# Cross-attention in another order of products: weighted memory rows, then value weights

## What was changed

Before, values = normalised memory x value weights, and the output of a head = probabilities x values. After, the probabilities first weigh the rows of the memory (`weigh_memory`: contraction over the 256 memory tokens, two heads at a time), and the result meets the value weights (`weigh_values`: contraction over 1,024). The memory is loaded a second time with its tokens on the partitions (`rows_raw`, 1 MB), the norm of a memory token is multiplied into its probabilities, and the gain into the weighted rows. The weight units are reordered, the keys of heads 2 and 3 (`memory_keys(4)` to `(7)`) stand behind the query projection, and `turn_y`, `turn_h` and `turn_q` (transposes) stand inside the projections.

```diff
 U_MK = 12
-U_OUT = 16
-U_MV0 = 20
-U_WQ = 22
+U_OUT = 14
+U_WQ = 18
+U_MK2 = 22
+U_MV0 = 24
 U_MV1 = 26
 U_WO = 28
 U_FF = 32
...
+RAW_JOIN = ((U_OUT + 3, 2), (U_WQ + 1, 1), (U_WQ + 2, 1), (U_FF + 4, 2), (U_FF + 6, 2))
+HI_JOIN = ((U_OUT + 2, 2), (U_FF + 2, 2))
...
-            mv_hi = sb("mv_hi", [P, MT, D], F32R, r1)
-            mv_lo = sb("mv_lo", [P, MT, D], F32R, r1)
+            rows_raw, rows_lo = split_in_place("rows_raw", [P, MT, D], r1)
+            rows_hi = sb("rows_hi", [P, MT, D], F32R, r1)
...
-                return mk_done, (KT // 2) * ((u - U_MK) // 2 + 1)
+                return mk_done, KT // 2
+            if U_MK2 <= u < U_MV0:
+                return mk_done, KT
...
-            if u == U_MV1:
-                return mv_half_done, 1
             if u < U_FF:
-                return mv_done, 2 if u < U_MV1 else 4
+                return pv_done, 1 if u < U_MV1 else 2
...
+        PM_BANK, PM_AFTER = (1, 4, 0, 1, 0, 1, 0, 1), (0, 0, 0, 2, 6, 8, 10, 12)
+        pm_parts = (mem_hi, mem_lo), (mk_hi, mk_lo)
+        def of_memory_tile(ap, m):
+            return ap.rearrange("p (i m t) -> p m i t", i=2, m=MT)[:, m, :, :]
...
-                    sp.wait_ge(mv_done, 2 * MT)
+                    sp.wait_ge(pv_done, 1)
...
-            for u in range(U_MK + 1, UNITS):
+            for u in range(U_MK + 1, U_MV0):
+                load_unit(u)
+            sp.wait_ge(s_done, 2)
+            sp.dma_start(rows_raw[:, :, :], mem_rows_in).then_inc(rows_loaded, 16)
+            for u in range(U_MV0, UNITS):
...
-            split_to(U_MK + 4)
+            split_to(U_OUT + 2)
             head_norm(1)
             mk_hi_of(2)
-            split_to(U_OUT + 1)
+            y_hi_of(0)
+            split_to(U_OUT + 3)
             mk_hi_of(3)
-            y_hi_of(0)
-            split_to(U_OUT + 2)
-            mk_hi_of(4)
+            split_to(U_OUT + 4)
             y_hi_of(1)
-            mk_hi_of(5)
-            split_to(U_OUT + 3)
-            mk_hi_of(6)
-            split_to(U_OUT + 4)
-            mk_hi_of(7)
+            split_to(U_WQ + 2)
...
-            def mv_hi_of(b, m):
-                n = 2 * b + m
-                act.wait_ge(mv_done, n + 1)
-                copy(mv_hi[:, m, b * 512:(b + 1) * 512], ps[:, n % 2, :], stat[:, 4 + m:5 + m]).then_inc(mv_hi_ready, 1)
-            split_to(U_WQ + 2)
-            mv_hi_of(0, 0)
-            for g in range(2):
-                h_hi_of(0, G_X, g)
+            h_hi_of(0, G_X, 0)
+            split_to(U_WQ + 3)
+            h_hi_of(0, G_X, 1)
             trunk_norm(0, 8).then_inc(rx_ready, 1)
-            split_to(U_WQ + 3)
-            mv_hi_of(0, 1)
-            split_to(U_MV1 + 2)
+            split_to(U_WQ + 4)
...
-                copy(a0_hi[:, b * 512:(b + 1) * 512], ps[:, P_BANK[b], :]).then_inc(p_hi_ready, 1)
+                for m in range(MT):
+                    last = copy(of_memory_tile(a0_hi[:, b * 512:(b + 1) * 512], m), of_memory_tile(ps[:, P_BANK[b], :], m),
+                                stat[:, 4 + m:5 + m])
+                last.then_inc(p_hi_ready, 1)
+            def rows_hi_of():
+                act.wait_ge(rows_loaded, 16)
+                copy(rows_hi[:, :, :], rows_raw[:, :, :]).then_inc(pm_hi_ready, 1)
+            def pm_hi_of(j):
+                act.wait_ge(pm_done, j + 1)
+                for e in range(2):
+                    kt = 2 * (j % 4) + e
+                    copy(pm_parts[j // 4][0][:, kt, :], ps[:, PM_BANK[j], e * N_MEM:(e + 1) * N_MEM],
+                         gains[:, G_MEM + kt:G_MEM + kt + 1]).then_inc(pm_hi_ready, 1)
             def o_hi_of(b):
                 act.wait_ge(o_turned, b + 1)
                 copy(a1_hi[:, b * 512:(b + 1) * 512], ps[:, OT_BANK[b], :]).then_inc(o_hi_ready, 1)
+            split_to(U_MK2 + 1)
             q_of(0)
+            split_to(U_MK2 + 2)
             q_hi_of(0)
             q_of(1)
-            split_to(U_WO + 1)
+            mk_hi_of(4)
+            q_hi_of(1)
             softmax(0)
-            q_hi_of(1)
-            split_to(U_WO + 2)
+            rows_hi_of()
+            mk_hi_of(5)
             p_hi_of(0)
-            split_to(U_WO + 3)
+            split_to(U_MV0 + 1)
+            mk_hi_of(6)
+            split_to(U_MV0 + 2)
+            mk_hi_of(7)
+            pm_hi_of(0)
             softmax(1)
-            mv_hi_of(1, 0)
+            pm_hi_of(1)
+            pm_hi_of(2)
             p_hi_of(1)
+            pm_hi_of(3)
+            split_to(U_MV1 + 2)
+            pm_hi_of(4)
+            pm_hi_of(5)
             o_hi_of(0)
-            mv_hi_of(1, 1)
+            pm_hi_of(6)
+            pm_hi_of(7)
             split_to(U_WO + 4)
-            split_to(U_FF + 1)
             o_hi_of(1)
+            split_to(U_FF + 2)
+            h_hi_of(1, G_FFN, 0)
             split_to(U_FF + 3)
-            h_hi_of(1, G_FFN, 0)
-            split_to(U_FF + 4)
             h_hi_of(1, G_FFN, 1)
...
+            def weights_low(b):
+                dve.wait_ge(p_hi_ready, b + 1)
+                c = slice(b * 512, (b + 1) * 512)
+                for m in range(MT):
+                    last = V.scalar_tensor_tensor(of_memory_tile(a0_lo[:, c], m), of_memory_tile(ps[:, P_BANK[b], :], m), stat[:, 4 + m:5 + m],
+                                                  of_memory_tile(a0_hi[:, c], m).bitcast(F32), ALU.mult, ALU.subtract)
+                last.then_inc(p_lo_ready, 1)
+            def rows_low():
+                dve.wait_ge(pm_hi_ready, 1)
+                V.tensor_tensor(rows_lo[:, :, :], rows_raw[:, :, :], rows_hi[:, :, :].bitcast(F32), ALU.subtract).then_inc(pm_lo_ready, 1)
+            def pm_low(j):
+                for e in range(2):
+                    kt = 2 * (j % 4) + e
+                    hi, lo = pm_parts[j // 4]
+                    dve.wait_ge(pm_hi_ready, 1 + 2 * j + 2)
+                    V.scalar_tensor_tensor(lo[:, kt, :], ps[:, PM_BANK[j], e * N_MEM:(e + 1) * N_MEM], gains[:, G_MEM + kt:G_MEM + kt + 1],
+                                           hi[:, kt, :].bitcast(F32), ALU.mult, ALU.subtract).then_inc(pm_lo_ready, 1)
+            lo_to(U_MK2 + 1)
+            low_of(a1_lo, a1_hi, 3, 0, q_hi_ready, q_lo_ready)
+            lo_to(U_MK2 + 2)
+            row_max(0)
+            mk_low(4)
+            low_of(a1_lo, a1_hi, 4, 1, q_hi_ready, q_lo_ready)
+            mk_low(5)
+            weights_low(0)
+            rows_low()
+            mk_low(6)
+            lo_to(U_MV0 + 1)
+            mk_low(7)
+            pm_low(0)
+            row_max(1)
+            lo_to(U_MV0 + 2)
+            pm_low(1)
+            pm_low(2)
+            pm_low(3)
+            weights_low(1)
+            lo_to(U_MV1 + 1)
+            weighted(0)
+            lo_first_half()
+            pm_low(4)
+            pm_low(5)
+            low_of(a1_lo, a1_hi, OT_BANK[0], 0, o_hi_ready, o_lo_ready)
             lo_to(U_MV1 + 2)
-            low_of(a1_lo, a1_hi, 3, 0, q_hi_ready, q_lo_ready)
-            row_max(0)
+            pm_low(6)
+            pm_low(7)
             lo_to(U_WO + 1)
-            low_of(a1_lo, a1_hi, 4, 1, q_hi_ready, q_lo_ready)
-            lo_to(U_WO + 2)
-            low_of(a0_lo, a0_hi, P_BANK[0], 0, p_hi_ready, p_lo_ready)
-            row_max(1)
-            lo_first_half()
-            weighted(0)
-            low_of(a0_lo, a0_hi, P_BANK[1], 1, p_hi_ready, p_lo_ready)
-            mv_low(1, 0)
-            low_of(a1_lo, a1_hi, OT_BANK[0], 0, o_hi_ready, o_lo_ready)
-            lo_to(U_WO + 3)
-            mv_low(1, 1)
             lo_first_half()
             weighted(1)
-            lo_to(U_FF)
+            lo_to(U_WO + 3)
             low_of(a1_lo, a1_hi, OT_BANK[1], 1, o_hi_ready, o_lo_ready)
+            lo_to(U_WO + 4)
+            add_out(1, 0, WO_BANK[0])
+            lo_first_half()
+            h_lo_of(1, G_FFN, 0)
             lo_to(U_FF + 1)
-            lo_first_half()
-            add_out(1, 0, WO_BANK[0])
+            add_out(1, 1, WO_BANK[1])
             lo_to(U_FF + 2)
-            h_lo_of(1, G_FFN, 0)
-            add_out(1, 1, WO_BANK[1])
-            lo_first_half()
             h_lo_of(1, G_FFN, 1)
...
-            memory_keys(3)
             def turn_y(g):
                 pe.wait_ge(y_ready, g + 1)
                 turn(Y_BANK[g], 0, yc[:, g * 512:(g + 1) * 512], 4).then_inc(y_turned, 1)
+            memory_keys(3, LOWER)
             turn_y(0)
-            memory_keys(4)
-            turn_y(1)
-            for o in range(5, KT):
-                memory_keys(o)
-            def both_blocks(u0, a_hi, a_lo, banks, ready, done, inside=None):
+            memory_keys(3, UPPER)
...
-            def memory_values(b, m, kts=range(KT)):
-                n, u0 = 2 * b + m, (U_MV0, U_MV1)[b]
-                if kts[0] == 0:
-                    if n < 2:
-                        pe.wait_ge(mk_lo_ready, KT)
-                    else:
-                        pe.wait_ge(mv_lo_ready, n - 1)
-                for kt in kts:
```

(191 more changed lines are left out.)

## The computation

```python
# x (1, 1024, 1024), mem (1, 256, 1024), 4 heads of 256, hidden size 4096, all float32
def cross_attention(hn, mem_n, w_q, w_kv, w_o):
    q = (hn @ w_q).reshape(B, S, XATTN_HEADS, XATTN_DH)
    k, v = jnp.split(mem_n @ w_kv, 2, axis=-1)
    k = k.reshape(B, M, XATTN_HEADS, XATTN_DH)
    v = v.reshape(B, M, XATTN_HEADS, XATTN_DH)
    s = jnp.einsum('bshd,bmhd->bhsm', q, k).astype(jnp.float32) * (XATTN_DH ** -0.5)
    p = jax.nn.softmax(s, axis=-1).astype(v.dtype)
    o = jnp.einsum('bhsm,bmhd->bshd', p, v).reshape(B, S, D_MODEL)
    return o @ w_o

h = h + parallel_mixer(rmsnorm(h, norm_mix_g[l]), w_in[l], ..., w_out[l], cos, sin)
h = h + cross_attention(rmsnorm(h, norm_x_g[l]), rmsnorm(mem, norm_mem_g[l]), xa_w_q[l], xa_w_kv[l], xa_w_o[l])
h = h + squared_relu_mlp(rmsnorm(h, norm_ffn_g[l]), ffn_w1[l], ffn_w2[l])
return rmsnorm(h, final_norm_g)
```

## Baseline

| | |
|---|---|
| device time, median of 3 | 333.92 us |
| profiled execution: its own time, span of its slowest core | 333.38 us, 331.6 us |
| span of the cores, granted TensorE clock | 330.5 to 331.6 us, 0.995 to 0.999 of full speed |
| busy share of the span: TensorE, VectorE, ScalarE | 98%, 79%, 70% |
| matmuls | 1,884 |
| DMA | 78.90 MB, mean 238 GB/s |
| chain that ended last | TensorE 92%, DMA 3%, VectorE 2% |

### Its profile

The page is one execution under the profiler, slowest core; times in us unless marked ns, Lnnn a source line. Parts: engine busy times, 40 slices in busy tenths (PEclk is TensorE's granted clock), DMA queues, the critical chain, the costliest instruction groups (busy, mean ns, idle before and its releaser), DMA issues.

```text
span 331.6 us, 4879 instructions; the slowest of 8 cores (330.5 to 331.6 us)
## 1 busy us (share of the span) xinstructions
PE 323.8 (98%) x1884; PEld 282.6 (85%) x1884; DVE 263.3 (79%) x328; ACT 233.5 (70%) x337; POOL 9.7 (3%) x11
## 2 busy tenths in 40 slices
PE   8899999999999999999999999999999999999993
PEld 8799999988788888899998888888888888888883
DVE  2588788899779766998898484979898997797744
ACT  4579998875678536558784594667899887797713
POOL 0000000000000019000000000000000000000000
PEclk9999999999999999999999999999999999999998
DMA  7999995259600030759799959939999999999601
GB/s 187 312 314 304 333 339 199 70 206 278 246 2 1 2 126 2 253 155 343 222 322 332 355 180 303 330 128 293 320 331 354 341 350 349 341 347 352 230 3 63
DMA packets 13671, 78.90 MB, mean 238 GB/s; under 512 B 1648, under 2 KB 2128, under 8 KB 5584
## 3 DMA queue, kind: packets, MB, share of 16 engines
q1 hardware_dynamic: 13360, 78.38, 71.1%
q10 hardware_dynamic: 288, 0.22, 0.2%
HBM read 78.06 MB, written 0.52 MB: 237 GB/s over the span
## 4 chain that ended last, share of the span: by engine, by line
PE 92%; DMA 3%; DVE 2%; ACT 1%; SPq 1%; issue 1%; DVEq 0%; ACTq 0%
PE ps L1577 27%; PE ps L1579 27%; PE ps L1578 27%; DMA w_raw<-wk_in 3%; PE ps L1775 3%; PE ps L1807 2%; PE ps L1815 1%; PE ps L1837 1%; SPq L597 1%; PE ps L1641 0%; PE ps L1828 0%; PE ps L1610 0%; PE ps L1638 0%; SPq L593 0%; PE ps L1613 0%
## 5 line engine op out<-in xcount | busy, mean ns | idle before, releaser
L667 ACT ACTIVATE w_parts<-w_raw 128x2048 fp32r<-128x2048 f32 x40 | 75.7, 1909 | 2.1 <-DMA w_raw<-w_in 2.1
L1106 DVE TENSOR_TENSOR w_parts<-w_raw,w_parts 128x2048 fp32r<-128x2048 f32 x22 | 50.2, 2288 | 5.8 <-ACT w_parts L667 5.5
L1577 PE MATMUL ps<-w_parts,a_hi 128*128 128x512 f32 (+1 forms) x132 | 51.3, 389 | 0.0
L1578 PE MATMUL ps<-w_parts,a_hi 128*128 128x512 f32 x120 | 46.8, 390 | 0.0
L667 ACT ACTIVATE w_hi<-w_raw 128x2048 fp32r<-128x2048 f32 x22 | 41.7, 1912 | 1.8 <-DMA w_raw<-w_in 1.7
L1578 PE MATMUL ps<-w_raw_lo,a_hi 128*128 128x512 f32 (+1 forms) x100 | 38.1, 381 | 0.0
L1577 PE MATMUL ps<-w_hi,a_hi 128*128 128x512 f32 x88 | 34.9, 397 | 0.0
L1106 DVE TENSOR_TENSOR w_raw_lo<-w_raw,w_parts 128x2048 fp32r<-128x2048 f32 x15 | 33.8, 2284 | 0.5 <-ACT w_parts L667 0.5
L1577 PE MATMUL ps<-w_parts,xt_hi 128*128 128x272 f32 x112 | 32.5, 291 | 0.2
L1579 PE MATMUL ps<-w_parts,xt_raw_lo 128*128 128x272 f32 x112 | 31.9, 284 | 0.0
L1578 PE MATMUL ps<-w_parts,xt_hi 128*128 128x272 f32 x112 | 31.8, 284 | 0.0
(11 more groups left out here) (238 smaller groups left out, 720.0 us busy)
## 6 DMA issues: line engine op xcount, KB each, us to landing
w_raw<-w_in SPq DMA_DIRECT2D x62, 1024.0 KB, 12.1
xr_raw<-xr_in SPq DMA_DIRECT2D x7, 512.0 KB, 9.2
xt_raw<-xt_in SPq DMA_DIRECT2D x6, 512.0 KB, 7.4
w_raw<-wk_in SPq DMA_DIRECT2D x3, 528.0 KB, 10.4
mem_raw<-mem_in SPq DMA_DIRECT2D x1, 1024.0 KB, 5.9
w_raw<-wk_in SPq DMA_DIRECT2D x2, 264.0 KB, 5.0
own_x<-first_in SPq DMA_DIRECT2D x2, 256.0 KB, 5.1
xt_raw<-first_in SPq DMA_DIRECT2D x2, 256.0 KB, 6.6
```

The costliest lines, as they stand in the source:

```text
L667: return A.activation(dst, src, ACT.Copy, scale=scale)
L1106: V.tensor_tensor(lo_of(u), raw_of(u), hi_of(u).bitcast(F32), ALU.subtract).then_inc(w_lo_ready, 1)
L1577: T.matmul(dst, a_hi, b_hi, start=start, stop=False)
L1578: T.matmul(dst, a_hi, b_lo, start=False, stop=False)
```

## Timing with the edit

Slower: a run takes 1.5% more time than it did.

The changed kernel took 338.39 us (median of 5), against 333.57 us for the kernel before on the same chip (median of 5). The ratio is 1.0148, 95% interval 1.0135 to 1.016. The change made the kernel slower by about 5 us.

A forecast was written before the change was run, and what follows sets the result against it. The prediction took TensorE, busy for all 120 us from 150 to 270 us, as the bound. Removing 2.5 us of its work against 1 to 2 us of new stalls gave about 1 us net gain: 332.6 us, range 330.8 to 337.0.

The forecast's parts named there:

- TensorE's own work: Values and their weighing on TensorE: 25.2 us of matmuls before, 22.7 us after, removing 2.5 us, all on the path.
- The work added to the other engines: VectorE gets low parts of the rows and of 16 weighted pieces, about 7 us more in a 50 us stretch.
- I expect stalls of 1 to 2 us there: Output and query projection and the weighing of the memory: TensorE waits 1 to 2 us for operands VectorE makes.
- strongest way to the other side: Scores to output projection: VectorE late, four or five hand-overs cost 1.5 to 2 us each; 341 us; over 2% slower 0.08.
- What is added lies off the path as long as it fits: Second memory copy (1 MB, about 3 us of DMA) and VectorE's extra 7 us (idle some 14 us) stay off the path.
- the DMA engines have room before 230 us: Loads before 230 us: DMA share 0.63 to 0.79 in three stretches leaves room for about 3 us more.
- The gain of 1 us: Whole kernel: 2.5 us removed from TensorE, stalls of 1 to 2 us added, net gain about 1 us.

## Review

### Why the prediction was wrong

It said 332.6 us, 330.8 to 337.0; measured were 338.4 us, 4.8 us more than before instead of about 1 us less.

**TensorE's own work: right.** The sum replaced 96 matmuls of 512 columns and 24 of 256 by 192 of 256, 2.5 us less. The new matmuls start every 0.120 us, against 0.118 us in the sum. Taken from the starts on one core, the values and their weighing occupy 25.6 us of TensorE before, and both steps 23.1 us after. The 2.5 us were really removed.

**The work added to the other engines: right in size.** About 7 us more for VectorE were predicted; it was busy for 269.6 instead of 263.3 us. That the average leaves room for it was also true, and did not help.

**"I expect stalls of 1 to 2 us there": the first step that failed.** The stretch from the first memory keys to the MLP has waits of 5.3 us, and took 96.2 us instead of 92.5 us, although 2.5 us of work had gone. That leaves 3.7 - (5.3 - 2.5) = 0.9 us that no run attributes. Most of the 5.3 us are a matter of the order in which low parts are made, not of VectorE's load: splitting the second copy of the memory earlier, at a moment when VectorE is idle, took 1.8 us out of the stretch, making the first MLP unit's low part ahead of other work took 2.0 us out, and with both it took 92.4 us. The prediction knew of these hand-overs and even listed them; its strongest way to the other side put 1.5 to 2 us on each of four or five and had the MLP start with no weights split ahead. Measured were one of 1.9 us, at the MLP's first weight unit, one of 1.0 us, and the others at 0.7 us or less. The mechanism was named; the term of 1 to 2 us for it was too small by more than 3 us. It could have been seen in the diff: VectorE was to make the low part of the rows (2.28 us) and of a weight unit (2.29 us) ahead of the keys' low parts for which TensorE waits.

**"What is added lies off the path as long as it fits", and "the DMA engines have room before 230 us": the second step that failed.** The extra copy itself fitted: from 150 to 200 us the stream moved 16.0 MB instead of 14.8 MB on core 4. But idle DMA time is no room for the weights behind it. A weight unit's slot is released only when the unit has been used, and the change releases four units later: those of the values of heads 0 and 1 and of heads 2 and 3 are now held to the end of each weighing of values, and the units loaded behind them queue up. Before 211 us the queue of loads stood for 14.6 us behind a matmul (7.1 us the longest there before the change). From 200 to 230 us the stream moved 5.7 MB instead of 7.9 MB. At 230 us it was thus 1.0 MB behind, and 2.0 MB behind in weights, since 1 MB was the extra copy. It then ran at 338 to 345 GB/s from 240 to 300 us, by core, as fast as before the change (343 to 346 GB/s), so it caught up nothing, and finished with a tail of 2.0 MB after 310 us where there had been 0.03 MB (1.9 to 3.4 MB over the cores, against 0.9 MB at most). The Trainium skill, "HBM Reference", section "Specifications (TRN2)", states about 358 GB/s for each core when both cores that share a memory stream; the 338 to 346 GB/s of these stretches lie a little below it.

**The main cause.** The kernel got slower because its end is the later of two chains, and the change lengthened both: TensorE's, by 5.3 us of waits for low parts against 2.5 us of removed work, and that of the weights, whose slots were held longer. With only the order of the low parts mended the kernel took 338.3 us, ratio 1.0139, and the stretch from the last transpose to the last matmul took up to 4.6 us longer on some cores (95.8 instead of 91.2 us), 1.6 us of it at the lower granted clock behind a wait for late weights. With only the stream relieved, by loading half of the last twelve weight units, it took 337.9 us, ratio 1.0118, with every wait ahead of the MLP still there. With both mended, the stream by taking up two slots of the weight ring earlier, so with the same work and the same bytes, it took 334.7 us, ratio 0.9975 (0.9953 to 0.9997) to the kernel before on the same chip, which took 335.3 us there. In the changed kernel itself the first chain sets most of the 5 us (3.7 us before the MLP on all cores), the MLP's first units add 0.5 us, and the second chain shows only as 0.3 to 0.8 us on four of the eight cores; it decides what mending the first is worth.

**The gain of 1 us was not there even so.** With both chains mended TensorE still needed 183.6 us from the first memory keys to its last matmul, against 182.8 us before the change. Ahead of the last transpose the 2.5 us of removed work are used up by the hand-overs that are left (about 1.6 us) and by the 0.9 us above that no run attributes. Behind it TensorE needed 0.9 us more than before the change, nearly all in two waits ahead of the MLP's second and third weight units.

### What to carry to other kernels

When a kernel's main engine never waits, removed work is worth at most itself, and each piece of filler that goes with it uncovers a hand-over: walk through the helper engines' lists in program order, and ask at every hand-over what stands ahead of the operand in the list. Ask too until when each prefetch slot is now held, since idle DMA time behind a full ring is no room. If mending a wait that the trace shows brings nothing, look for the second chain and mend both in one run before giving up the theory. And add up what the mended kernel still needs: a loss that is made good is not yet the gain that was forecast.

### What the runs showed of the hardware that was not expected

- Two engines' instructions that end at almost the same moment (238.68 and 238.69 us) are enough for the list of waits to name the wrong one. Only VectorE's order was changed, and the wait of 1.93 us that was put down to ScalarE was gone.
- Cores that run the same program get their last weights at different moments once the stream is the limit. With only the order of the low parts mended, the stretch from the last transpose to the last matmul was 91.5 us on core 7 and 95.8 us on core 6 of one execution, and the time is that of the last core. With the stream relieved as well it was 91.2 to 91.4 us on all of them. Why one core is served later than its neighbour the runs do not show.
- A late operand can cost more than its wait. On core 6 of that execution TensorE stood idle for 2.21 us, and the eight matmuls behind it ran at a granted clock of 0.51, one every 0.43 us instead of 0.23, which cost about 1.6 us more. A wait of 2.6 us at the same place, on core 6 of the kernel with only the first MLP unit's low part made earlier, left the clock at 1.00, so it does not follow each time.
- A matmul with fp32r operands and 512 columns starts every 0.23 us here and one with 256 columns every 0.12 us. The Trainium skill, "TensorE: Matmul & The Clock Gate", section "Wait — 56ns, not 53.3ns?", has N / 2.4 GHz + 2.5 ns, which gives 0.216 and 0.109 us for N columns of 512 and 256; the measured paces are 7 to 10% longer, at a granted clock of 1.00, and they are what the sums go by.
